# Second token half's norms: sums in four column groups, root and reciprocal on 72 columns, spread back by TensorE

## The chip, the cores and the metric

The kernel runs on one core of a Trainium2 chip. The metric is the device time of one execution in microseconds (us), the median of several runs.

## The reference

One inference step of a two-layer decoder on 512 prompt tokens and 8 x 8 sample tokens, model width 1024. Each layer is an FFN at half weight, a mixer with three head groups (SSD, GLA, dilated attention) and a second FFN; all three and the end of the step begin with an RMS norm over the width:

```python
def rmsnorm(x, w):
    xf = x.astype(jnp.float32)
    y = xf * lax.rsqrt(jnp.mean(xf * xf, axis=-1, keepdims=True) + EPS)
    return (y * w.astype(jnp.float32)).astype(x.dtype)

for l in range(DEPTH):                      # DEPTH = 2
    h = modulate(rmsnorm(x, norm_w[0]), mod[:, 0], mod[:, 1])
    x = x + 0.5 * mod[:, 2] * swiglu(h, ffn1_w_in, ffn1_w_out)
    h = modulate(rmsnorm(x, norm_w[1]), mod[:, 3], mod[:, 4])
    mix, new = token_mixers(h, ...)         # begins with h @ w_in
    x = x + mod[:, 5] * mix
    h = modulate(rmsnorm(x, norm_w[2]), mod[:, 6], mod[:, 7])
    x = x + 0.5 * mod[:, 8] * swiglu(h, ffn2_w_in, ffn2_w_out)
return rmsnorm(x, norm_f)
```

## The kernel before

The residual stream stands in `xT`, transposed: 128 partitions, eight tiles `d` (`DT = 8`) of the width, and 576 token columns (512 prompt tokens, then 64 sample tokens). The columns are worked in two halves of `HALF = 288`. Large products run in a split form: operand and weight are each cut into a high and a low part, and `products` (L347) issues three matmuls for each pair of tiles.

A norm needs, for every token, the sum of squares over all eight tiles and all 128 partitions. ScalarE squares the tiles and VectorE adds them into `rms`; then TensorE multiplies by a matrix of ones, `sum_squares` (L475), which sums over the partitions and leaves every sum in all 128 partitions of a PSUM bank; ScalarE takes the root (`root`, L480) and VectorE the reciprocal in place (`inverse`, L483). From then on `rms` holds one factor for each token in every partition, and VectorE scales the tiles with it (`scale_x`, L832). ScalarE makes the high part of a scaled tile, VectorE the low part (`shift_low`, L836), and TensorE's products wait for the low parts by a count (`h_ready`).

The first half's norm is made while the stage before is still adding its last tiles. The second half's is made inside the stage that uses it: ScalarE in `second_root` (L801), TensorE in `second_sums` (L808), VectorE in `second_inverse` (L813). There are six of them: the mixer and the second FFN of layer 0, all three blocks of layer 1, and the final norm. Each engine runs its instructions in the order in which they are written, and semaphores link the engines (`last_square`, `sumsq`, `root`, `inverse`).

Where they stand on TensorE:

- In an FFN (`ffn_block`, from L1117) the opening units run over the first token half, unit 0 and then unit 1, with eight steps `kt` for each of two sides; `second_sums` stands between unit 0 and unit 1 of the first half. The second half of unit 0 follows unit 1 and waits for VectorE's low parts of that half.
- In the mixer, `first_groups(0)` (L2150) runs two output groups over eight steps, with `second_sums` ahead of the seventh step; `third_group(0)` (L2163) runs one group over eight steps; then `first_groups(1)` needs the second half's low parts.
- In the final stage (L3577) `second_sums` comes first, then the transposes of the five token tiles `t`, eight for each (two groups `c` of four). Those of tiles 0 and 1 need the first half's scaled tiles alone. VectorE scales the first half, makes the second half's reciprocal, copies tiles 0 and 1 out of PSUM (`keep_y`, L3601), scales the second half and copies the rest; ScalarE copies the other half of each tile.

In the mixer ScalarE's part of the norm is written out in place, at L2277 to L2280. `ones`, `ident` (the identity matrix) and `CW = 32` (columns of a group) are constants; `P = 128`.

Of the kernel before, what the change touches and what calls it, by code (L numbers as in the profile page):

```python
# [18 lines left out]
ACT = mybir.ActivationFunctionType  # L19
AX = mybir.AxisListType  # L20

D = 1024
# [6 lines left out]
P = 128  # L29
# [97 lines left out]
def program(nc, A, O):  # L127
    ctx = ExitStack()
    with ctx:
# [10 lines left out]
        def sem(name):  # L140
            if name not in stage_sems:
                stage_sems[name] = stage_ctx.enter_context(nc.semaphore(name))
            return stage_sems[name]
# [325 lines left out]
        def square_half(e, d, h):  # L469
            return e.activation(half(sq[:, d % 2, :], h), half(xT[:, d, :], h), ACT.Square)  # L470
# [4 lines left out]
        def sum_squares(e, h, bank):  # L475
            e.matmul(PS[:, bank, 0:HALF], ones[:], half(rms, h), start=True, stop=False, skip_group_check=True)
            return e.matmul(PS[:, bank, 0:HALF], ones[:], half(sq[:, 1, :], h), start=False, stop=True,
                            skip_group_check=True)

        def root(e, h, bank):  # L480
            return e.activation(half(rms, h), PS[:, bank, 0:HALF], ACT.Sqrt, scale=1.0 / D, bias=epsc[:])
# [312 lines left out]
        def finish_x(e, q, pending, own):  # L794
# [3 lines left out]
            add_second(e, link, m, DT - 1, b, own).then_inc(sem(q + "x_whole"), 1)  # L798
            e.wait_ge(sem(q + "x_whole"), 1)

        def second_root(e, q):  # L801

            e.wait_ge(sem(q + "x_whole"), 1)
            square_half(e, DT - 1, 1).then_inc(sem(q + "last_square"), 1)
            e.wait_ge(sem(q + "sumsq"), 1)
            root(e, 1, 1).then_inc(sem(q + "root"), 1)

        def second_sums(e, q):  # L808

            e.wait_ge(sem(q + "last_square"), 1)  # L810
            sum_squares(e, 1, 1).then_inc(sem(q + "sumsq"), 1)

        def second_inverse(e, q):  # L813

            e.wait_ge(sem(q + "root"), 1)
            inverse(e, 1).then_inc(sem(q + "inverse"), 1)
            e.wait_ge(sem(q + "inverse"), 1)

        def sample_scale(e, link, k, s4):
            link(e.tensor_tensor(s4, xT[:, :, SEQ:T].rearrange("p d (b i) -> p d b i", i=NI),  # L820
# [108 lines left out]
        def ffn_block(l, q, k, m_gate, n0, next_units, pending):  # L929
# [11 lines left out]
            if True:  # L941
# [109 lines left out]
                with nc.Block(no_gpsimd_drain=True) as block:  # L1051
# [58 lines left out]
                    def _(e):  # L1110
# [6 lines left out]
                        for h in range(2):  # L1117
                            for n, w in enumerate((u0, u1)):
                                if h == 0:
                                    e.wait_ge(w_split, n0 + n + 1)  # L1120
                                if n == 1:
                                    for side in range(2):
                                        for kt in range(DT):
                                            ins = plain(w, side, kt, 2 * QW * side, h, 2 + 2 * side + h)
                                    continue
                                order = [*made, *rest] if h == 0 else range(DT)
                                for kt in order:
                                    if h or kt not in made:
                                        e.wait_ge(sem(q + "h_ready"), opened(kt, h) + 2 * h)
                                    for side in range(2):  # L1130
                                        ins = plain(w, side, kt, 2 * QW * side, h, 6 * side + h, order)
                                if h == 1:
                                    ins.then_inc(group_done, 1)
                                elif pending:
                                    second_sums(e, q)
# [608 lines left out]
        for l in range(DEPTH):  # L1744
# [144 lines left out]
            with nc.Block(no_gpsimd_drain=True) as block:  # L1889
# [46 lines left out]
                def _(e):  # L1936
# [226 lines left out]
                    def third_group(h):  # L2163

                        w = [slot_view(x, u_in + 1).rearrange("p (k n) -> p k n", k=DT) for x in (wH, wL)]
                        for kt in range(DT):
                            ins = products(e, [PS[:, bank_of(2) + h, 0:HALF]], [x[:, kt, :] for x in w],
                                           [x_parts(hH, hL, kt)[h]], kt == 0, kt == DT - 1)
                        return ins
# [98 lines left out]
                def _(e):  # L2268
# [8 lines left out]
                            e.wait_ge(sem(q + "x_whole"), 1)  # L2277
                            square_half(e, DT - 1, 1).then_inc(sem(q + "last_square"), 1)
                    e.wait_ge(sem(q + "sumsq"), 1)
                    root(e, 1, 1).then_inc(sem(q + "root"), 1)  # L2280
                    high(0, 1)
                    e.wait_ge(sem(q + "h_sample"), 1)
                    e.activation(samples_of_h(hH), ts.rearrange("p (d t) -> p d t", d=DT), ACT.Copy)\
# [1279 lines left out]
        with ExitStack() as st:  # L3563
            hf, yt = scoped(st, "final", [(DT, T), (NTT, D)])
            with nc.Block() as block:
# [11 lines left out]
                @block.tensor  # L3577
                def _(e):
                    second_sums(e, q)
                    for t in range(NTT):  # L3580
                        n = P if t < NCH else TS
                        if t >= 2:
                            e.wait_ge(sem("y_kept0"), t - 1)
                            e.wait_ge(sem("y_kept1"), t - 1)
                        for c in range(2):
                            for d in range(4):
                                if t in (0, 2):
                                    e.wait_ge(sem(q + "h_ready"), DT * (t // 2) + 4 * c + d + 1)
                                ins = e.transpose(PS[0:n, 2 + 2 * (t % 2) + c, d * P:(d + 1) * P],  # L3589
                                                  hf[:, 4 * c + d, t * P:t * P + n], ident[:])  # L3590
                            ins.then_inc(sem("y_turned"), 1)
# [66 lines left out]
```

## Time and profile before

| | |
|---|---|
| median of 3 runs | 2444.8 us (2440.6 to 2447.88) |
| span of the profiled execution, first to last instruction | 2444.5 us |
| mean granted TensorE clock in it | 0.989 of full speed |
| TensorE busy (matmuls) | 2378.6 us |
| VectorE busy | 1633.2 us |
| ScalarE busy | 1041.9 us |
| second-half norms at (start of VectorE's reciprocal) | 489.33, 842.95, 1257.17, 1685.43, 2036.48, 2429.81 us |

The profile is of one execution. Its times count from the first instruction. In its rows PE is TensorE (PEld its weight loads), DVE is VectorE, ACT is ScalarE; L352 is the line in `products` that issues the split matmuls, whatever stage they belong to. A float32 matmul (not the split kind) shows as two instructions, called passes below. Matmul durations overlap, since the engine is pipelined; the distance from one start to the next tells its pace.

### The profile page before, as it was taken

The page shows a single profiled execution, that of the slowest core. Times are in us where ns is not written, and L with a number is a line of the kernel's source. Part 1 is how long each engine was busy: PE and PEld are TensorE (multiplying, and loading weights), DVE is VectorE, ACT ScalarE, POOL GpSimd, SP SyncE. Part 2 cuts the span into 40 slices and gives each one's busy share as a digit, 9 for nine tenths or more (in the row PEclk, how much of TensorE's full clock was granted, in tenths as well). Part 3 has the DMA queues.
Part 4 walks back from the last instruction along what each step waited for, and adds up shares of the span by engine and source line. Part 5 has one row for each costly group of instructions (what it writes and reads, how often), then busy time and mean ns, then how long its engine had stood idle before and what let it go on. Part 6 is the DMA issues. An engine that isn't in the chain of part 4 may idle for free. (4 is left out here: it accounts for less than half of the span.)

```text
span 2444.5 us, 48393 instructions
## 1 busy us (share of the span) xinstructions
PE 2378.6 (97%) x18999; PEld 2240.0 (92%) x18999; DVE 1633.2 (67%) x2812; ACT 1041.9 (43%) x1723; POOL 11.4 (0%) x43
## 2 busy tenths in 40 slices
PE   7999999999999999999999999999999899999998
PEld 5998999899877999899999989988989789999997
DVE  7872684474877786278478538736668778846854
ACT  5541453242574554145255315414246645523532
POOL 0000000000000000000000000000000000000000
PEclk8999999999998999999999999999999999999998
DMA  8246335532233224623233463365121432333331
GB/s 297 88 127 220 119 103 175 187 92 71 73 122 106 70 74 136 228 89 98 83 87 86 155 199 89 103 226 165 45 91 53 147 99 58 98 89 91 88 88 63
DMA packets 367532, 285.84 MB, mean 117 GB/s; under 512 B 18273, under 2 KB 355479, under 8 KB 366982
## 3 DMA queue, kind: packets, MB, share of 16 engines
q1 hardware_dynamic: 366956, 283.36, 37.5%
q8 instruction: 115, 1.88, 0.3%
q14 instruction: 51, 0.42, 0.1%
q10 hardware_dynamic: 410, 0.18, 0.0%
HBM read 271.71 MB, written 11.79 MB: 116 GB/s over the span
## 5 line engine op out<-in xcount | busy, mean ns | idle before, releaser
L352 PE MATMUL PS<-f_xH,f_wqH 128*128 128x288 f32 x2140 | 635.0, 297 | 3.1 <-issue 3.0
L352 PE MATMUL PS<-f_xL,f_wqH 128*128 128x288 f32 x2140 | 632.2, 295 | 0.0
L352 PE MATMUL PS<-f_xH,f_wqL 128*128 128x288 f32 x2140 | 630.2, 294 | 0.0
L352 PEld LDWEIGHTS PS<-f_xH,f_wqH 128*128 128x128 f32 x2140 | 401.4, 188 | 5.9 <-issue 5.4
L352 PEld LDWEIGHTS PS<-f_xH,f_wqL 128*128 128x128 f32 x2140 | 403.4, 189 | 0.0
L352 PEld LDWEIGHTS PS<-f_xL,f_wqH 128*128 128x128 f32 x2140 | 401.9, 188 | 0.0
L352 PE MATMUL PS<-f_actH,f_wqH 128*128 128x288 f32 x1408 | 321.4, 300 | 1.3 <-DVE f_wqL L1048 1.3
L352 PE MATMUL PS<-f_actL,f_wqH 128*128 128x288 f32 x1408 | 315.6, 296 | 0.0
L352 PE MATMUL PS<-f_actH,f_wqL 128*128 128x288 f32 x1408 | 315.6, 296 | 0.0
L776 DVE SCALAR_TENSOR_TENSOR xT<-PS,modT,xT 128x288 f32<-128x288 f32 (+1 forms) x80 | 41.4, 517 | 359.7 <-PE PS L352 359.5
L352 PEld LDWEIGHTS PS<-f_actH,f_wqH 128*128 128x128 f32 x1408 | 230.8, 189 | 27.0 <-issue 25.0
L352 PEld LDWEIGHTS PS<-f_actL,f_wqH 128*128 128x128 f32 x1408 | 231.4, 189 | 0.2
L352 PEld LDWEIGHTS PS<-f_actH,f_wqL 128*128 128x128 f32 x1408 | 231.5, 189 | 0.0
L352 PE MATMUL PS<-mx_hH,in_wH 128*128 128x288 f32 x768 | 181.5, 308 | 8.2 <-DVE mx_hL L837 8.2
L1044 ACT ACTIVATE f_wqH<-wslot 128x1408 fp32r<-128x1408 f32 x64 | 87.9, 1373 | 203.2 <-PE PS L352 203.2
L352 PE MATMUL PS<-mx_hH,in_wL 128*128 128x288 f32 x768 | 172.7, 296 | 0.0
L352 PE MATMUL PS<-mx_hL,in_wH 128*128 128x288 f32 x768 | 172.3, 296 | 0.0
L1324 ACT ACTIVATE f_snaps<-PS 128x288 f32<-128x288 f32 x228 | 93.2, 409 | 136.7 <-PE PS L352 133.6
L1048 DVE TENSOR_TENSOR f_wqL<-wslot,f_wqH 128x1408 fp32r<-128x1408 f32 x64 | 104.0, 1625 | 55.7 <-ACT f_wqH L1044 54.2
L1483 DVE TENSOR_TENSOR f_wqL<-wslot,f_wqH 128x1536 fp32r<-128x1536 f32 x76 | 133.2, 1752 | 7.3 <-ACT f_wqH L1308 7.3
L352 PEld LDWEIGHTS PS<-mx_hH,in_wH 128*128 128x128 f32 x768 | 125.6, 190 | 12.8 <-issue 6.3
L1330 ACT ACTIVATE f_snaps<-PS 128x288 f32<-128x288 f32 x76 | 31.2, 411 | 236.0 <-PE PS L352 234.1
(562 smaller groups left out, 4282.8 us busy)
## 6 DMA issues: line engine op xcount, KB each, us to landing
wslot<-in_ffn_w_in SPq DMA_DIRECT2D x176, 512.0 KB, 5.0
masks<-in_w_mod SPq DMA_DIRECT2D x42, 1536.0 KB, 6.3
wslot<-in_ffn_w_out SPq DMA_DIRECT2D x64, 384.0 KB, 4.2
wslot<-in_w_in SPq DMA_DIRECT2D x48, 512.0 KB, 4.8
wslot<-in_ffn_w_out SPq DMA_DIRECT2D x64, 320.0 KB, 3.4
setup<-in_w_mod SPq DMA_DIRECT2D x6, 1536.0 KB, 13.3
wslot<-in_w_out SPq DMA_DIRECT2D x16, 512.0 KB, 4.6
dec<-in_cache_attn_k SPq DMA_DIRECT2D x16, 384.0 KB, 4.7
```

The costliest lines, as they stand in the source:

```text
L352: ins = e.matmul(outs[j], w, x_hl[j][part], start=(start and w is wh and part == 0), stop=(stop and w is wl), skip_group_check=True)
L776: return e.scalar_tensor_tensor(out=xd[:, 0:HALF], in0=PS[:, b, 0:HALF], scalar=mod_col(m, d), in1=xd[:, 0:HALF], op0=ALU.mult, op1=ALU.add)
L1044: e.activation(down_w(wqH, n), w_raw(n)[:, 0:HF * P], ACT.Copy).then_inc(w_hi, 1)
L1048: e.tensor_tensor(down_w(wqL, n), w_raw(n)[:, 0:HF * P], down_w(wqH, n).bitcast(F32), ALU.subtract)\
L1324: e.activation(dst, PS[:, bank, 0:HALF], ACT.Copy).then_inc(snap, 1)
L1330: e.activation(sgB, PS[:, unit_set(half, n), 0:HALF], ACT.Silu).then_inc(gate_ready, 1)
L1483: e.tensor_tensor(wqL[:, (3 + a) * QW:7 * QW], w_raw(n)[:, a * QW:4 * QW], wqH[:, (3 + a) * QW:7 * QW].bitcast(F32), ALU.subtract).then_in ...
```

## The change

The sums of the second half are made in four groups. `QH` is 288 x 32 / 128 = 72: group `g` takes the 72 tokens from `g * 72` on and puts their sums into 32 partitions of the bank, `g * 32` to `g * 32 + 31`, with 32 columns of the ones as stationary operand. So root and reciprocal cover 72 columns, each partition group another quarter of the tokens. `second_spread` then brings every quarter back to all partitions: a matmul with one column of the identity, repeated 128 times, as stationary operand picks row `g * 32`. VectorE copies the 288 columns from PSUM into `rms`.

`second_spread` is placed in TensorE's order at three places: in an FFN ahead of step `DT - 3` of unit 1, first side, first half; in the mixer ahead of step `DT // 2` of `third_group(0)`; in the final stage ahead of the first transpose. VectorE's reciprocal stays where it was and is followed by the wait for the spread and by the copy. In the mixer ScalarE's part calls the new `grouped_root`.

```diff
+        QH = HALF * CW // P
+
         def second_root(e, q):
...
             square_half(e, DT - 1, 1).then_inc(sem(q + "last_square"), 1)
+            grouped_root(e, q)
+
+        def grouped_root(e, q):
+
             e.wait_ge(sem(q + "sumsq"), 1)
-            root(e, 1, 1).then_inc(sem(q + "root"), 1)
+            e.activation(rms[:, HALF:HALF + QH], PS[:, 1, 0:QH], ACT.Sqrt, scale=1.0 / D, bias=epsc[:])\
+                .then_inc(sem(q + "root"), 1)
...
             e.wait_ge(sem(q + "last_square"), 1)
-            sum_squares(e, 1, 1).then_inc(sem(q + "sumsq"), 1)
+            for m, v in enumerate((half(rms, 1), half(sq[:, 1, :], 1))):
+                for g in range(P // CW):
+                    ins = e.matmul(PS[g * CW:(g + 1) * CW, 1, 0:QH], ones[:, 0:CW], v[:, g * QH:(g + 1) * QH],
+                                   start=(m == 0), stop=(m == 1), skip_group_check=True)
+            ins.then_inc(sem(q + "sumsq"), 1)
+
+        def second_spread(e, q):
+
+            e.wait_ge(sem(q + "inverse"), 1)
+            for g in range(P // CW):
+                ins = e.matmul(PS[:, 1, g * QH:(g + 1) * QH], ident[:, g * CW:g * CW + 1].to_broadcast([P, P]),
+                               rms[:, HALF:HALF + QH], start=True, stop=True, skip_group_check=True)
+            ins.then_inc(sem(q + "root"), 1)
...
             e.wait_ge(sem(q + "root"), 1)
-            inverse(e, 1).then_inc(sem(q + "inverse"), 1)
-            e.wait_ge(sem(q + "inverse"), 1)
+            e.reciprocal(rms[:, HALF:HALF + QH], rms[:, HALF:HALF + QH]).then_inc(sem(q + "inverse"), 1)
+            e.wait_ge(sem(q + "root"), 2)
+            e.tensor_copy(half(rms, 1), PS[:, 1, 0:HALF]).then_inc(sem(q + "inverse"), 1)
+            e.wait_ge(sem(q + "inverse"), 2)
...
                                         for kt in range(DT):
+                                            if h + side == 0 and kt == DT - 3 and pending:
+                                                second_spread(e, q)
                                             ins = plain(w, side, kt, 2 * QW * side, h, 2 + 2 * side + h)
...
                         for kt in range(DT):
+                            if h == 0 and kt == DT // 2:
+                                second_spread(e, q)
                             ins = products(e, [PS[:, bank_of(2) + h, 0:HALF]], [x[:, kt, :] for x in w],
...
                         for c in range(2):
+                            if t == 0 and c == 0:
+                                second_spread(e, q)
                             for d in range(4):
```

## Rows read from the trace of the kernel before

**Rows 1.** The page's busy times: TensorE, us, share of the span, instructions.

```profile
PE 2378.6 (97%) x18999; PEld 2240.0 (92%) x18999; DVE 1633.2 (67%) x2812; ACT 1041.9 (43%) x1723; POOL 11.4 (0%) x43
```

**Rows 2.** List of waits: who waited for whom, us in total, times, longest.

```profile
PE PS L352 <- DVE mx_hL L837: 8.2, 6, 2.2
```

**Rows 3.** Timeline of TensorE, mixer of layer 0: start us, us, instruction, count, idle before.

```profile
487.63 0.65 PE L476 MATMUL PS<-rms,ones 128*128 128x288 f32 x2
...
488.73 0.29 PE L352 MATMUL PS<-mx_hL,in_wH 128*128 128x288 f32 x1
...
491.76 0.30 PE L352 MATMUL PS<-mx_hH,in_wH 128*128 128x288 f32 x1
...
494.91 0.40 PE L352 MATMUL PS<-mx_hH,in_wH 128*128 128x288 f32 x1 [1.41 <-DVE mx_hL L837]
```

**Rows 4.** Timeline of ScalarE and of VectorE in the same stretch.

```profile
488.80 0.50 ACT L481 ACTIVATE rms<-PS,epsc 128x288 f32<-128x288 f32 x1 [1.84 <-PE PS L477]
...
489.33 1.95 DVE L484 RECIPROCAL rms<-rms 128x288 f32<-128x288 f32 x1 [1.36 <-ACT rms L481]
491.32 0.45 DVE L833 SCALAR_TENSOR_TENSOR mx_tmp<-xT,modA,rms 128x224 f32<-128x224 f32 x1
```

**Rows 5.** Timelines of TensorE and VectorE, second FFN of layer 0.

```profile
844.13 0.30 PE L352 MATMUL PS<-f_xH,u1H 128*128 128x288 f32 x1
...
848.40 0.29 PE L352 MATMUL PS<-f_xH,u1L 128*128 128x288 f32 x1
848.68 0.40 PE L352 MATMUL PS<-f_b12H,u0H 128*128 128x288 f32 x1
...
844.93 0.45 DVE L833 SCALAR_TENSOR_TENSOR f_hf<-xT,modA,rms 128x224 f32<-128x224 f32 x1
```

**Rows 6.** VectorE's groups by shape: count, busy us, mean ns of one, idle before.

```profile
L3454 DVE COPY ssd_out<-PS 128x384 f32<-128x384 f32 x4 | 2.0, 552 | 0.4 <-PE PS L2968 0.4
L2237 DVE COPY gla_in<-PS 128x256 f32<-128x256 f32 x4 | 1.7, 418 | 0.0
L2522 DVE RECIPROCAL small<-small 128x30 f32<-128x30 f32 x2 | 0.7, 340 | 0.1
```

**Rows 7.** Timeline of TensorE, first FFN: two other insertions between products.

```profile
188.94 0.42 PE L352 MATMUL PS<-f_actH,f_wqL 128*128 128x288 f32 x2
189.29 1.50 PE L404 MATMUL PS<-masks,cT 128*32 128x384 f32 x16
...
191.09 0.42 PE L352 MATMUL PS<-f_actL,f_wqH 128*128 128x288 f32 x2
...
257.25 0.75 PE L413 MATMUL PS<-ident,small 128*128 128x36 f32 x6
...
258.18 0.43 PE L352 MATMUL PS<-f_actL,f_wqH 128*128 128x288 f32 x2
```

**Rows 8.** Timelines of TensorE and VectorE, final stage.

```profile
2426.86 0.75 PE L476 MATMUL PS<-rms,ones 128*128 128x288 f32 x2 [1.81 <-ACT squares L470]
...
2428.18 3.51 PE L3589 MATMUL PS<-ident,final 128*128 128x128 f32 x16
...
2429.81 1.94 DVE L484 RECIPROCAL rms<-rms 128x288 f32<-128x288 f32 x1
...
2433.00 3.51 DVE L3597 SCALAR_TENSOR_TENSOR final<-xT,normf,rms 128x288 f32<-128x288 f32 x8
```

**Rows 9.** Stretches: length, busy us (count) of each engine, granted TensorE clock, DMA.

```profile
478.70:480.90 2.20, 0.00 (x0) 0.00 (x0) 1.58 (x4) 0.96 (x2) 0.39 (x4) 1.00 0.02 1
482.10:485.50 3.40, 3.17 (x14) 2.83 (x13) 3.33 (x10) 2.05 (x4) 0.00 (x0) 0.50 0.92 303
...
1675.50:1677.60 2.10, 0.00 (x0) 0.00 (x0) 1.53 (x4) 0.96 (x2) 0.38 (x4) 1.00 0.02 1
1677.70:1681.00 3.30, 2.61 (x18) 2.38 (x18) 3.23 (x10) 1.92 (x4) 0.00 (x0) 1.00 0.65 172
2427.70:2431.00 3.30, 3.30 (x14) 2.51 (x13) 3.30 (x7) 1.04 (x2) 0.00 (x0) 0.50 0.03 7
```

More of the change, by code:

```diff
@@ L2279, in _ @@
                     e.wait_ge(sem(q + "sumsq"), 1)
-                    root(e, 1, 1).then_inc(sem(q + "root"), 1)
+                    grouped_root(e, q)
                     high(0, 1)
```

## The prediction

> **What bounds the kernel now.** I read the page's busy times first: TensorE is busy for 97% of the span [rows 1], so an edit is worth what it does to the order of work on TensorE, and the other engines count only where TensorE waits for them. So next came the list of waits, for the places where a norm holds TensorE up. It has one: the products of the mixers' input projection wait for the low parts that VectorE makes, 8.2 us in all [rows 2]. Then the timeline around each of the six second-half norms: two mixers, three FFNs (the first one, fed by the setup, has no second half of this kind) and the final norm.
>
> In the mixer of layer 0 [rows 3, 4] the reader is to see a chain: sums on TensorE at 487.63, root on ScalarE at 488.80, reciprocal on VectorE from 489.33 for 1.95 us, first scaling at 491.32, and TensorE back at 494.91 after 1.41 us idle, ended by VectorE. All between 491.32 and 494.91 is VectorE work in a row, so whatever moves 491.32 moves TensorE's restart one for one. Layer 1's mixer repeats it, two in all. In an FFN [rows 5] the chain is all but hidden: TensorE's last product of the first half starts at 848.40 and the next at 848.68, where a step is 0.13, so it waits 0.15 us; the three FFNs are alike. In the final stage [rows 8] VectorE is the path: scalings, reciprocal, two copies of transposed tiles, scalings again from 2433.00, and TensorE's transposes hide under its first part.
>
> **Prices.** *Reciprocal over 72 columns.* 30 columns take 0.340 us [rows 6] and 288 take 1.95 [rows 4]: 6.24 ns a column, so 72 take 0.34 + 42 x 0.00624 = 0.60. 1.35 us comes off. *Copy of 288 columns out of PSUM.* 256 take 0.418 and 384 take 0.552 [rows 6]: 0.45. VectorE so works 0.90 us less per norm, but between the two steps it now stands and waits for TensorE, with the whole second-half chain queued behind. *Root.* At most the 0.50 it has [rows 4], less with 72 columns; it isn't on the path after the change, as the places below show.
>
> *Sums.* Before: from 487.63 to the second product after them at 488.73, less one step of 0.13, is 0.97 us [rows 3]; they are four passes of 0.24 (the profile shows a float32 matmul as two passes). After: 16 passes over 32 of the array's columns each, of 72 moving columns. The nearest row has the same 16 passes with 384 columns, put between the same kind of products [rows 7]: the row before it is a pair of products, 0.26, so it starts 0.35 - 0.26 = 0.09 late; from 189.29 to 191.09 is 1.80, less a pair, 1.54; in all 1.62. A pass of 288 columns takes 0.24, so one of 384 takes 0.32; with four groups side by side that is 4 x 0.32 = 1.28, and 0.34 is left for changing over and back. With 72 columns: 4 x 0.06 + 0.34 = 0.58 (between 0.24 without the changeover and 0.97). I take 0.58: TensorE gains 0.39.
>
> The Trainium skill (TensorEngine Tiling, Theoretical Speedup) promises up to four times for 32 columns, though the same page (Tiling Modes, Key Properties) says that changing the tiling mode drains the engine. By the first alone the sums would take 0.24 and the total below would be 5 x 0.34 = 1.7 us less; the row shows the drain, and I go by the row.
>
> *Spread.* Four float32 matmuls with a full 128-column stationary operand each: 8 passes of 72 columns. The nearest row has 6 such passes of 36 columns [rows 7]: from 257.25 to 258.18, less a pair of products, 0.67, and from its first start to its last end 0.75. That is 0.11 a pass, though 36 columns need only 0.03 (0.24 x 36 / 288); so the stationary operand, not the columns, sets the pace, and 72 columns, 0.06, don't change it. 8 passes: 0.67 + 2 x 0.11 = 0.89 of TensorE's time, 0.75 + 0.22 = 0.97 until the result is there. Ends: 8 x 0.06 = 0.48 if columns alone counted, 1.8 at the low clock, where the transposes come 0.21 apart (16 in 3.5 us, the last few faster [rows 8]). TensorE in sum does 0.89 - 0.39 = 0.50 us more per norm.
>
> **Mixers.** Where the spread stands decides. It comes ahead of the fifth of eight steps of the third group: 12 products of the first two groups and 12 of the third lie between the sums and it. In the rows that place is 491.76 [rows 3]; with shorter sums it is 491.37. The small reciprocal is done by about 489.1, so TensorE never waits for it, but VectorE waits 2.3 us for TensorE. The result is there at 491.37 + 0.97 = 492.34; 0.04 to wake (491.28 to 491.32 in [rows 4]), 0.45 copy, 0.04: first scaling at 492.87 instead of 491.32, **+1.55** each. TensorE itself arrives 0.50 later, which only eats into its wait: 1.41 + 1.55 - 0.50 = 2.5 us. Break-even would want the spread to start 1.55 us earlier, at 489.8. Two mixers: **+3.1**.
>
> **FFNs.** The spread stands ahead of the sixth of eight steps, 844.13 in [rows 5], 843.74 after. Result 844.71, copy until 845.20, first scaling 845.24 against 844.93: +0.31. TensorE's own arrival: 848.53 + 0.50 = 849.03 against 848.68, **+0.35**, the later of the two. Three FFNs: **+1.05**. ScalarE's work behind the root starts about a microsecond sooner; it then waits for VectorE as before and gives nothing.
>
> **Final stage.** Here the spread stands ahead of all transposes. Before, 16 of them run beside the first scalings, from 2428.18 to 2431.69 [rows 8]. After, they are queued behind TensorE's wait for the reciprocal, which VectorE begins only at 2429.81 and ends at 2430.41. At the low clock, which this stretch has [rows 9]: spread from 2430.45, 1.7 us, then 12 transposes x 0.21 until the third tile is turned, 2434.95 with its tail; VectorE's second tile copy of 0.69 follows, so scaling begins at 2435.6, not 2433.00: **+2.6**. At the high clock: 2430.45 + 0.89 + 12 x 0.11 + 0.2 = 2432.9, copy until 2433.5, **+0.5**. TensorE stands for 3 us ahead of this (in the trace it was low there after 1.8 us idle [rows 8]), so I take 2.6.
>
> **The clock.** The wait of 2.5 us in each mixer is longer than the 2.2 us that the list of waits has as its longest there [rows 2]. In layer 0 TensorE did nothing from 478.7 to 480.9 and then ran at 0.5, 1.2 GHz, from 482.1 to 485.5; in layer 1 the same idle 2.1 us at 1675.5 left it at 1.0, 2.4 GHz [rows 9]. A low stretch of 3.4 us costs half of it, **1.7**. I take one fall in the two mixers, with none and both as the ends. The Trainium skill (TensorE: Matmul & The Clock Gate, What's actually happening) says that the gate's watch runs on its own time and isn't started by the kernel; that would explain why like gaps end differently here, and no row here speaks against it.
>
> **Sum.** 3.1 + 1.05 + 2.6 + 1.7 = 8.4 us on the profiled execution's span of 2444.5. The median of the runs, 2444.8, lies 0.3 above that span, so I add to it: 2453.2.
>
> **Rivals.** *The clock holds.* No fall behind the longer waits and transposes at 2.4 GHz: 3.1 + 1.05 + 0.5 = 4.7, 2449.5. For it speaks layer 1's unpunished gap, against it that the waits grow and that the final stage is low already. Chance 0.22.
>
> *The spread is paced by its columns.* 0.48 instead of 0.89: mixers +1.14, FFNs about 0, final 1.8 at the low clock, one fall 1.7: 5.8, 2450.6. The row of 36 columns speaks against it. Chance 0.1.
>
> *Not slower: the delay is taken back.* If, after a norm, TensorE's next long wait is timed by something that doesn't move with it (a weight transfer, VectorE's backlog in the mixer), the delays of mixers and FFNs end there. It decides from 1.55 us of such slack on; TensorE does wait again later in a mixer, for split weights. Then only the last stage remains, 0.5 to 2.6, which no run could tell from nothing: 2446.4. Against it: ScalarE and VectorE begin that split only when TensorE has finished a group, so it moves along. Chance 0.08.
>
> *Worse.* Two falls, or one in an FFN as well: 10.1 to 11.8, 2455 to 2456.6. Chance 0.1. The forecast itself, 7 to 9.5 us, has 0.5.
>
> That the change doesn't do what it says I leave out: the waits in the diff force its order.
>
> **How the numbers follow.** A measurement of this kernel can tell about 0.3%, 7.3 us, from no change; the line lies at 2452.1. Above it lie "worse" and 0.44 of the forecast's 0.5, together 0.54. Below it lie the clock rival, the cheap spread, the rest of the forecast and the taken-back delay, 0.46; of the last I give half, 0.04, to a gain, if waits that end sooner than now come with the slack. The range runs from the taken-back delay, 2446.4, to a fall in an FFN besides both mixers, 2456.6; the forecast's own is 2451.8 to 2454.3.
>
> **What will show it.** Right: in a mixer VectorE's reciprocal ends at about 489.1, its copy starts near 492.4, and TensorE's idle time ahead of the first product of the second half is about 2.5 us instead of 1.41. In the final stage all transposes stand behind the spread and the second scalings start 2 to 3 us later. Wrong: spread passes less than 0.08 apart; a copy that starts right after the reciprocal; transposes of the last stage at 0.11; a mixer's delay that is gone by its end.

## The result, and the profile after

The changed kernel took 2457.84 us in the median of 11 runs (2451.84 to 2462.94), the kernel before 2447.02 in the same sitting (11 runs, the three of the table above, with 2444.8, among them). One of these eleven took 3274.87 us, a slow run that the ratio leaves out, and the median of the other ten is 2446.2. The ratio is 1.0042, 95% interval 1.0030 to 1.0054, so the change costs 10.3 us (7.3 to 13.2). The prediction had the direction right, and 8.4 us, which lies inside that interval; but 2457.84 lies above the range's end of 2456.6. Three later sittings of the same kernel gave 2453.52, 2455.62 and 2455.42 us, ratios 1.0037, 1.0049 and 1.0036.

The profiled execution took 2455.34 us, its span is 2453.6. First the page's busy times and, from the list of waits, the line that stood in [rows 2] and a new one (who waited for whom: us in total, times, longest):

```profile
PE 2382.3 (97%) x19119; PEld 2243.8 (91%) x19119; DVE 1628.3 (66%) x2818; ACT 1042.0 (42%) x1723; POOL 11.5 (0%) x43
DVE rms L837 <- PE PS L828: 14.3, 6, 3.2
PE PS L352 <- DVE mx_hL L858: 10.8, 6, 2.5
```

Against [rows 1] TensorE works 3.7 us more and VectorE 4.9 us less: the 0.8 us that VectorE saves in each norm is there, and buys nothing, because VectorE now stands 14.3 us waiting for the spread. In the mixers TensorE's waits for low parts grow from 8.2 to 10.8 us.

Mixer of layer 0: the product ahead of the sums in the kernel before, then timelines of TensorE, ScalarE and VectorE in the changed kernel, as [rows 3, 4]:

```profile
487.50 0.30 PE L352 MATMUL PS<-mx_hH,in_wL 128*128 128x288 f32 x1
```

```profile
486.51 0.29 PE L352 MATMUL PS<-mx_hH,in_wL 128*128 128x288 f32 x1
486.73 0.33 PE L820 MATMUL PS<-rms,ones 128*32 128x72 f32 x8
487.36 0.29 PE L352 MATMUL PS<-mx_hL,in_wH 128*128 128x288 f32 x1
...
490.39 1.01 PE L828 MATMUL PS<-rms,ident 128*128 128x72 f32 x8
...
491.41 0.30 PE L352 MATMUL PS<-mx_hL,in_wH 128*128 128x288 f32 x1
...
495.51 0.40 PE L352 MATMUL PS<-mx_hH,in_wH 128*128 128x288 f32 x1 [2.48 <-DVE mx_hL L858]
487.32 0.32 ACT L812 ACTIVATE rms<-PS,epsc 128x72 f32<-128x72 f32 x1 [0.63 <-PE PS L820]
487.68 0.60 DVE L835 RECIPROCAL rms<-rms 128x72 f32<-128x72 f32 x1
491.43 0.46 DVE L837 COPY rms<-PS 128x288 f32<-128x288 f32 x1 [3.15 <-PE PS L828]
491.93 0.45 DVE L854 SCALAR_TENSOR_TENSOR mx_tmp<-xT,modA,rms 128x224 f32<-128x224 f32 x1
```

The reader sees the reciprocal done at 488.28 and VectorE idle until 491.43. From the sums to the first scaling it was 3.69 us and is 5.20, and from the sums to TensorE's restart 7.28 and 8.78; layer 1 has 7.35 and 8.77. The sums themselves now start 0.22 us behind the product ahead of them (486.51, 486.73), where before it was the usual step of 0.13 (487.50, 487.63). So the whole delay is read from that product: to the restart it was 7.41 us and is 9.00, 1.59 more, and in layer 1 7.48 and 9.00, 1.52 more.

Second FFN of layer 0: the old sums and the second product behind them in the kernel before, then TensorE and VectorE in the changed kernel, as [rows 5]:

```profile
841.06 0.75 PE L476 MATMUL PS<-rms,ones 128*128 128x288 f32 x2
...
842.27 0.29 PE L352 MATMUL PS<-f_xL,u1H 128*128 128x288 f32 x1
```

```profile
841.13 0.33 PE L820 MATMUL PS<-rms,ones 128*32 128x72 f32 x8
843.62 1.01 PE L828 MATMUL PS<-rms,ident 128*128 128x72 f32 x8
848.78 0.29 PE L352 MATMUL PS<-f_xH,u1L 128*128 128x288 f32 x1
848.91 0.40 PE L352 MATMUL PS<-f_b12H,u0H 128*128 128x288 f32 x1
844.67 0.46 DVE L837 COPY rms<-PS 128x288 f32<-128x288 f32 x1 [1.98 <-PE PS L828]
```

From the sums to the second half's first product it was 7.62 us and is 7.78 (here the sums start 0.36 and 0.35 us behind the product ahead of them, so nothing is added there), and TensorE no longer waits there: 848.91 follows 848.78 at the usual step of 0.13. The other two FFNs have 7.77 and 7.76 (7.63 and 7.62 before).

Final stage, VectorE and then TensorE, as [rows 8]:

```profile
2433.14 3.52 DVE L3624 SCALAR_TENSOR_TENSOR final<-xT,normf,rms 128x288 f32<-128x288 f32 x8
2436.57 0.60 DVE L835 RECIPROCAL rms<-rms 128x72 f32<-128x72 f32 x1
2439.24 0.46 DVE L837 COPY rms<-PS 128x288 f32<-128x288 f32 x1 [2.07 <-PE PS L828]
2440.17 0.69 DVE L3631 COPY final<-PS 128x512 f32<-128x512 f32 x1 [0.47 <-PE PS L3616]
2441.80 0.69 DVE L3631 COPY final<-PS 128x512 f32<-128x512 f32 x1 [0.94 <-PE PS L3616]
...
2437.22 1.98 PE L828 MATMUL PS<-rms,ident 128*128 128x72 f32 x8 [3.14 <-DVE rms L835]
2439.00 3.57 PE L3616 MATMUL PS<-ident,final 128*128 128x128 f32 x16
```

All transposes now come after the spread, and VectorE waits for each tile. The second scalings begin at 2442.41, 5.84 us after the reciprocal's start; before it was 3.19 (2429.81 to 2433.00). The stage loses 2.65 us.

The clock, in two stretches right behind the mixers' long waits and in the final stage (columns as in [rows 9]):

```profile
496.80:500.20 3.40, 3.40 (x17) 3.40 (x16) 3.21 (x10) 2.19 (x5) 0.00 (x0) 0.50 0.02 5
1694.90:1698.30 3.40, 3.40 (x17) 3.40 (x16) 3.40 (x11) 2.19 (x6) 0.00 (x0) 0.50 0.00 0
2435.60:2442.40 6.80, 5.17 (x24) 4.99 (x24) 3.32 (x7) 0.60 (x1) 0.00 (x0) 0.50 0.00 1
```

So the places read in the profile give 1.59 + 1.52 (mixers) + 0.16 + 0.14 + 0.14 (FFNs) + 2.65 = 6.2 us. That leaves about 4 of the 10.3, and the runs below were made for these 4. (The expectations below count the mixers from the sums, 1.50 and 1.42, and so have 6.0.)

### The profile page after: what moved, and what is told of

The parts are those of the page before. It is cut to its first block and busy times, and to the rows that moved or that the text cites. A ratio compares the mean times of both kernels' runs of the same rounds, so it can differ in the third digit from the quotient of the medians.

```text
span 2453.6 us, 48641 instructions
## 1 busy us (share of the span) xinstructions
PE 2382.3 (97%) x19119; PEld 2243.8 (91%) x19119; DVE 1628.3 (66%) x2818; ACT 1042.0 (42%) x1723; POOL 11.5 (0%) x43
## 5 line engine op out<-in xcount | busy, mean ns | idle before, releaser
L352 PE MATMUL PS<-mx_hH,in_wH 128*128 128x288 f32 x768 | 182.3, 309 | 10.8 <-DVE mx_hL L858 10.8
```

The source lines that it names most:

```text
L352: ins = e.matmul(outs[j], w, x_hl[j][part], start=(start and w is wh and part == 0), stop=(stop and w is wl), skip_group_check=True)
```

## The experiments

Every run stands beside the kernel before on the same chip; "us" of a ratio is the ratio less one, times 2446.

**The three parts, each alone.** A norm outside the named part is made as before:

```diff
         def second_sums(e, q):
...
+            if q[0] not in NEW:          # 'm' mixers, 'f' FFNs, 'o' final stage
+                sum_squares(e, 1, 1).then_inc(sem(q + "sumsq"), 1)
+                return
```

and so in the root, the spread and the reciprocal.

> The grouped norm at the two mixers alone; FFNs and final norm as before. Theory (place and clock): in each mixer TensorE's wait ahead of the second half grows from 1.4 to 2.5 us and the first scaling comes 1.5 us later after the sums; a longer wait is mostly followed by a low stretch of 3.4 us, 1.6 us lost, so 2 x (1.5 + 1.6) = 6.2 us more than before, ratio 1.0025. Rival (the falls in the profile were chance): 3.0 us, 1.0012, and no low stretch right behind these waits. Rival (delay taken back later in the mixer): under 1 us.

> The grouped norm at the final norm alone. Theory: the transposes queue behind the spread at the low clock, second scalings start 2.6 us later, 2.6 us more than before, ratio 1.0011. Rival (the clock in that stretch is chance): 0.5 us, 1.0002. Nothing else in the profile moves.

> The grouped norm at the three FFNs alone. Theory: TensorE's wait of 0.15 us there takes up part of its 0.3 us of added work, so 3 x 0.16 = 0.5 us more, ratio 1.0002, not to be told from before. Rival (what the profile doesn't explain of the 10 us sits here): 2 us or more, ratio above 1.0008.

Mixers: 1.0021 (1.0009 to 1.0032), 5.1 us. The wait is 2.49 and 2.50 us, and behind layer 1's there is a low stretch, behind layer 0's none. Final stage: 1.0002 (0.9992 to 1.0013), 0.5 us. FFNs: 0.9998 (0.9984 to 1.0011). The mixers come between theory (6.2) and rival (3.0), and the interval of 2.2 to 7.8 excludes neither. The final stage's profile shows the whole delay, with the second scalings 5.83 us behind the reciprocal's start:

```profile
2430.33 0.59 DVE L848 RECIPROCAL rms<-rms 128x72 f32<-128x72 f32 x1
...
2436.16 3.51 DVE L3637 SCALAR_TENSOR_TENSOR final<-xT,normf,rms 128x288 f32<-128x288 f32 x8
```

but 0.5 us (-2.0 to 3.2) neither confirms 2.6 nor refutes it. The parts sum to 5.1 us, with some 5 either way; the whole is 10.3. That hints at a cost that only the whole has, without showing one.

**The mixer's second wait filled with matmuls.** Ten matmuls of the ones (20 passes) into a free bank keep TensorE at work in the wait:

```diff
                     third_group(0)
+                    warm(e, 7, 10)
                     first_groups(1)
```

> The changed kernel with ten float32 matmuls of 128 columns put between the third group and the second half in the mixers, where TensorE waits; their output is not used. Theory (the longer wait brings the clock down): no low stretch behind these waits, 3.2 us less than the changed kernel, so about 7 us over before, ratio 1.0029. Rival (the falls have another cause, or were chance): as the changed kernel, 10 us over before, 1.0042, with low stretches near the same places.

```profile
493.56 2.39 PE L863 MATMUL PS<-ones 128*128 128x128 f32 x20
496.20 0.40 PE L352 MATMUL PS<-mx_hH,in_wH 128*128 128x288 f32 x1 [0.25 <-DVE mx_hL L858]
```

The wait is down to 0.25 us, from sums to restart it is still 8.78, and no low stretch follows in either mixer. The ratio is 1.0045 (1.0029 to 1.0060), 11.0 us: by the time rather the rival, though the interval just reaches the theory's 1.0029. In the profile each mixer now has its low stretch ahead of the second half, behind the 2.2 us wait for the first products (481.5 to 484.9, 1676.1 to 1679.6).

**The whole again, and its place in the mixer moved.** The spread goes from the middle of the third group to ahead of the last step of the first two groups:

```diff
                             if h == 0 and kt == DT - 2:
                                 second_sums(e, q)
+                            if h == 0 and kt == DT - 1:
+                                second_spread(e, q)
...
-                            if h == 0 and kt == DT // 2:
-                                second_spread(e, q)
```

> The changed kernel itself, timed beside its variants on one chip. The three parts alone were 3.2 us (mixers), 0.4 (final stage) and -1.1 (FFNs) against the kernel before, 2.5 us in sum; the whole was 10.3, with intervals of about 3 us on each. If the parts add up, this comes near 1.0015 of the kernel before; if the whole costs more than its parts, it stays at 1.003 to 1.0054. By the instruction path alone (two mixers 1.5 us each, three FFNs 0.16, final stage 2.6) it would be 6.1 us, 1.0025, and whatever lies above that is time at the low clock: the mean granted clock of its executions was 0.9871, that of the kernel before 0.9891.

> The changed kernel with the spread of both mixers moved from the middle of the third group to ahead of the eighth step of the first two groups, 1.6 us earlier than now. Theory (the place of the spread costs VectorE's start, and the longer idle gap brings the low clock): the spread starts near 488.7, the copy near 489.7, the first scaling near 490.2, before the 491.32 of the kernel before; the idle gap ahead of the second half falls from 2.5 us to about 1; it is 5 to 7 us faster than the changed kernel. Rival (the time is in the FFNs and the final stage, or spread over the run): TensorE now waits for the reciprocal in the middle of its products, and the time stays within 2 us of the changed kernel.

The whole again: 1.0037 (1.0024 to 1.0050), 9.0 us. Its parts add up to 1.0021 by their ratios (the 1.0015 above should read 1.0010 for its 2.5 us), with 0.0020 either way, so that the whole costs more than its parts is not shown. With the early spread: 1.0020 (1.0010 to 1.0030), 4.9 us. Timelines of TensorE and then of VectorE, layer 0:

```profile
488.63 1.08 PE L828 MATMUL PS<-rms,ident 128*128 128x72 f32 x8 [0.25 <-DVE rms L835]
...
493.83 0.40 PE L352 MATMUL PS<-mx_hH,in_wH 128*128 128x288 f32 x1
490.24 0.45 DVE L854 SCALAR_TENSOR_TENSOR mx_tmp<-xT,modA,rms 128x224 f32<-128x224 f32 x1
```

The sums stand at 486.93, so the first scaling comes 3.31 us after them (before 3.69) and the restart 6.90 in both mixers (before 7.28 and 7.35). TensorE now waits 0.25 us for the reciprocal, and its wait ahead of the second half is down to 0.28 us (493.42, the product before, to 493.83, less a step). Moving the spread gave back 2 x 1.88 = 3.8 us in the profile and 4.2 by the ratios (some 4 either way): the place of the spread is what the mixers cost. The expected 5 to 7 us held one more low stretch.

**Another order in the final stage, and the best of both.** TensorE turns the first tile ahead of the spread, and VectorE copies that tile before it waits:

```diff
-                            if t == 0 and c == 0:
+                            if t == 1 and c == 0:
                                 second_spread(e, q)
...
-                    second_inverse(e, q)
-                    for t in range(2):
-                        keep_y(t)
+                    e.wait_ge(sem(q + "root"), 1)
+                    e.reciprocal(rms[:, HALF:HALF + QH], rms[:, HALF:HALF + QH]).then_inc(sem(q + "inverse"), 1)
+                    keep_y(0)
+                    e.wait_ge(sem(q + "root"), 2)
+                    e.tensor_copy(half(rms, 1), PS[:, 1, 0:HALF]).then_inc(sem(q + "inverse"), 1)
+                    keep_y(1)
+                    e.wait_ge(sem(q + "inverse"), 2)
                     scaled(1)
```

> The changed kernel with another order in the final stage: TensorE turns the first tile before the spread, and VectorE copies that tile before it waits for the spread. Theory (2.6 us of the change is the transposes that queue behind the spread): the second scalings start near 2440 instead of 2442.4, and the time falls by 2 to 3 us. Rival (the final stage alone measured only 0.4 us): the time falls by under 1 us.

> New norm in the mixers and the final stage alone, with the early spread and the other order of the final stage; the FFNs as before. Theory: 0.7 to 1.1 us gained in each mixer and up to 1 us in the final stage, 1 to 3 us below the kernel before, ratio 0.999 to 0.9995, at the edge of what can be told. Rival (the whole costs more than its parts wherever the spread stands): 2 us or more above it.

From the reciprocal's start to the second scalings it is 4.14 us instead of 5.84:

```profile
2438.75 0.59 DVE L3636 RECIPROCAL rms<-rms 128x72 f32<-128x72 f32 x1
2439.26 0.63 DVE L3631 COPY final<-PS 128x512 f32<-128x512 f32 x1
2441.42 0.46 DVE L3639 COPY rms<-PS 128x288 f32<-128x288 f32 x1 [1.53 <-PE PS L828]
...
2442.89 3.52 DVE L3624 SCALAR_TENSOR_TENSOR final<-xT,normf,rms 128x288 f32<-128x288 f32 x8
```

The gain of 1.7 us is real in the profile and less than the 2 to 3 expected, since the spread still takes 2 us at the low clock. By time it isn't told: 1.0033 (1.0022 to 1.0043) against 1.0037. The best of both, with old FFNs, has 6.90 us in both mixers and 0.94 us lost in the final stage, and 1.0003 (0.9993 to 1.0012): no change that can be told. So with the spread in these places, and without the FFNs, the change costs little or nothing, and the 1 to 3 us of gain that were expected don't show.

**Both long waits of the mixers filled,** in the changed kernel and in the kernel before (five matmuls in its second wait):

```diff
+                    warm(e, 7, 9)
                     first_groups(0)
...
                     third_group(0)
+                    warm(e, 7, 10)
                     first_groups(1)
```

**The spread still later,** behind the third group's last step, in the changed kernel; and the changed kernel a third time:

```diff
                             ins = products(e, [PS[:, bank_of(2) + h, 0:HALF]], [x[:, kt, :] for x in w],
                                            [x_parts(hH, hL, kt)[h]], kt == 0, kt == DT - 1)
+                            if h == 0 and kt == DT - 1:
+                                second_spread(e, q)
```

> The changed kernel, timed once more beside the kernel before, because its two sittings gave 10.3 and 9.0 us over it where the terms that the profile shows give 6.0 (two mixers 1.50 and 1.42, three FFNs 0.16, the final stage 2.64) and one more low stretch in the mixers 1.7, together 7.7. By the terms it comes near 1.0031; a cost that the terms don't hold keeps it at 1.0037 or more.

> The changed kernel with plain matmuls of the ones in both long waits of each mixer, 18 passes (about 2.1 us) in the wait ahead of the first products and 20 in the one ahead of the second half. In the profiles so far a low stretch of 3.4 us began within 2.5 us behind one of these two waits in every one of the changed kernel's mixers. Theory (the waits bring the low clock, and each stretch costs 1.7 us): no low stretch begins in either mixer, and the time is 3 to 3.5 us below the changed kernel's. Rival (the low stretches come anyway and only pick their place): the time stays within 1 us of the changed kernel's, with low stretches elsewhere, or later in the mixers.

> The kernel before with plain matmuls of the ones in the same two waits, 18 passes in the first and 10 in the second (1.41 us). Theory: the one low stretch of its mixers (behind the first wait) is gone, 1.7 us faster, ratio 0.9993. Rival: no difference.

> The changed kernel with the mixers' spread behind the last step of the third group instead of ahead of its fifth: 12 products of 0.133 us, 1.60 us later. Theory (TensorE's restart follows the place of the spread one for one, and nothing later in the mixer takes the delay back): from the sums to the restart 10.4 us instead of 8.77, the wait about 4.1, and 3.2 us more than the changed kernel. Rival (the mixer's later waits take the delay back): the restart moves, the time doesn't.

The stretches of both mixers, first with both waits filled, then of the changed kernel:

```profile
480.00:505.00 25.00, 24.27 (x197) 23.47 (x198) 18.22 (x42) 11.47 (x21) 0.25 (x4) 1.00 0.54 159
1680.00:1705.00 25.00, 23.84 (x194) 22.84 (x193) 17.53 (x41) 9.61 (x20) 0.38 (x4) 1.00 0.51 160
```

```profile
480.00:505.00 25.00, 21.17 (x156) 20.37 (x157) 17.36 (x40) 10.44 (x20) 0.00 (x0) 0.93 0.53 159
1680.00:1705.00 25.00, 21.84 (x163) 21.00 (x162) 16.53 (x39) 10.57 (x19) 0.00 (x0) 0.93 0.51 159
```

Filled, both mixers run at 1.00 throughout, and so they do in the profile of the kernel before with its waits filled; four profiles of the changed kernel have seven low stretches in eight mixers. So the matmuls do hold the clock there. But the time stays: 1.0042 (1.0030 to 1.0055) against 1.0049 (1.0031 to 1.0067) of the changed kernel, and 0.9999 (0.9990 to 1.0008) in the kernel before. The theories wanted 3 and 1.7 us less. No run excludes them by itself, since each comparison has 2 to 5 us either way, but all three fillings come out on the rival's side. The changed kernel's third sitting, 12.0 us, lies above the 7.7 of its terms, and its interval just reaches them (7.6).

The late spread does what the working says, from the sums at 489.39 to the restart 10.36 us:

```profile
489.39 0.33 PE L820 MATMUL PS<-rms,ones 128*32 128x72 f32 x8
...
494.63 1.01 PE L828 MATMUL PS<-rms,ident 128*128 128x72 f32 x8
...
499.75 0.61 PE L352 MATMUL PS<-mx_hH,in_wH 128*128 128x288 f32 x1 [4.11 <-DVE mx_hL L858]
```

1.58 us more in each mixer, 1.6 expected. Its time is 1.0072 (1.0060 to 1.0084), 17.6 us, so it costs 5.6 us more than the changed kernel beside it by the ratios and 8.0 by the medians, where 3.2 were expected (which lies within the some 5 us either way). Late against early spread, 1.0072 against 1.0020, is clear of noise. In the late spread's profile the two mixers hold 17.0 us of low stretches (482.4 to 489.2, 499.5 to 502.9, 1690.7 to 1694.2, 1707.8 to 1711.2), where the kernel before has one of 3.4.

**What the clock costs over all executions.** Each execution has its mean granted clock on record; its span times one less that clock is taken here as the time that the low level cost. Means in us (kernels before: their own sittings):

| kernel | lost to the clock | the rest of the span |
|---|---|---|
| before, 4 groups of 17 to 29 | 25.9 to 27.7 | 2417.3 to 2418.0 |
| changed, 4 sittings | 31.7, 27.5, 32.3, 30.3 | 2424.3, 2425.1, 2423.3, 2423.8 |
| changed, both waits filled | 29.0 | 2425.3 |
| before, both waits filled | 24.0 | 2419.4 |
| changed, early spread | 28.0 | 2420.7 |
| changed, late spread | 34.9 | 2426.9 |
| before, 20 matmuls at the start (below) | 30.8 | 2414.8 |

The changed kernel loses some 4.0 us more to the clock than the one before (1.3, 6.4 and 2.6 in the three sittings that have both), and the rest of its span is 6.4 longer. Filling the waits, beside the unfilled kernels of the same sitting, takes 3.3 and 1.9 us off the first column and adds 2.0 and 1.7 to the second; why, these runs don't tell. The split is a rough one. Time at the low clock is counted as lost whether or not it made the execution longer: the last row has 3.1 us more in the first column than the kernel before beside it (27.7), and its time is the same. And one execution of the mixers alone shows a mean clock of 0.940, by this sum 147 us lost, and took 2451.21 us like the others, which show 0.985 to 0.991.

**Two waits for transfers, and code loads.** In all four profiles of the changed kernel TensorE waits 1.7 to 2.1 us for modulation weights near 1655 (0.43 in the kernel before; 0.41 to 0.65 in the parts alone, 0.46 in the best of both), and in three of them 1.0 to 1.2 us for cached keys near 1925 (before: none). TensorE's timeline in the changed kernel:

```profile
1657.02 1.50 PE L404 MATMUL PS<-masks,cT 128*32 128x384 f32 x16 [1.78 <-DMA masks<-in_w_mod]
...
1925.46 0.66 PE L3011 MATMUL PS<-ident,dec 128*128 128x128 f32 x4 [1.04 <-DMA dec<-in_cache_attn_k]
```

The weight transfer of the first of these rows, from its issue to its landing (packets, MB and share of the instruction queue; issue, KB, us to landing), in the changed kernel and in the one before:

```profile
q8 instruction: 1, 0.02, 0.8%
...
masks<-in_w_mod SPq DMA_DIRECT2D x1, 1536.0 KB, 7.4
```

```profile
q1 hardware_dynamic: 924, 2.21, 93.8%
issues: line engine op xcount, KB each, median us to landing
masks<-in_w_mod SPq DMA_DIRECT2D x1, 1536.0 KB, 6.1
```

A packet of 16 KB on the instruction queue falls into the first, and it takes 7.4 us instead of 6.1. Over the transfers of this kind between 1600 and 1655 in the 17 profiles of this study, those with such a packet 0.8 to 5.2 us after the issue mostly take 6.7 to 7.7 us, those with none, or one from 5.4 us on, mostly 6.0 to 6.5 (one of 8.7 without a packet, with both waits filled, and one of 7.9 with a packet after 5.8 us don't fit). The Trainium skill (Runtime: NRT & Kernel Launch, Instruction fetch mechanics) says that a sequencer draws its code in 16 KiB blocks over a DMA queue of its own, and calls the cost mostly hidden; the size agrees, and here the cost isn't hidden from the transfer beside it. The change adds 120 matmuls and as many weight loads, so its blocks are due at other places. To test that, matmuls of the ones at the very start, while TensorE waits for its first operand, move them again:

```diff
+                e.wait_ge(s_masks, 3)
+                for _ in range(30):          # 20 in the kernel before
+                    e.matmul(PS[:, 7, 0:P], ones[:], ones[:], start=True, stop=True, skip_group_check=True)
                 e.wait_ge(s_masks, N_MASKS)
```

> The changed kernel itself, for comparison on the same chip: 9 to 12 us over the kernel before, with the waits of 1.7 to 1.9 us for the modulation weights near 1655 and 1.0 to 1.2 us for the cached keys near 1925.

> The changed kernel with 30 matmuls of the ones more at the very start, where TensorE waits for its first operand anyway. They add nothing to the path but move the points at which code is loaded about 13 us ahead in layer 1 (10 such matmuls moved them by 4.1 us in an earlier run, 19 by 8.3). Theory (the change's added instructions move a code load into the modulation weights' transfer and another one into the issue of the cached keys' loads): the transfer takes 6.0 to 6.3 us again, the wait is back near 0.45, the wait for cached keys is gone, and 2.5 us of the changed kernel's time go. Rival (the transfers are slow for another reason, such as their start): both waits stay, and the time too.

> The kernel before with 20 such matmuls more at the start, so that the code load that follows the modulation weights' transfer in layer 1 falls about 8.6 us earlier, into that transfer. Theory: the transfer takes 7.1 to 7.5 us instead of 6.1, TensorE's wait near 1655 grows from 0.43 to 1.7 or so, and the kernel before is 1.3 us slower with no change of its norms. Rival: the transfer keeps its 6.1 us.

The changed kernel itself gave 1.0036 (1.0023 to 1.0048), 8.8 us, with waits of 2.06 us for the modulation weights and, against the expectation, of only 0.32 for the cached keys.

With the 30 matmuls the same transfer (the one behind the first load of the mixer's weights) is issued at 1661.16, no packet falls into it (the one that did now comes 5.0 us ahead of the issue, 9.6 earlier where 13 were expected), it takes 6.2 us, and TensorE's wait for it is back at 0.52:

```profile
1667.36 1.50 PE L404 MATMUL PS<-masks,cT 128*32 128x384 f32 x16 [0.52 <-DMA masks<-in_w_mod]
```

The wait for cached keys is gone too. The time is the same, though: 1.0039 (1.0022 to 1.0056) against 1.0036, so the 2.5 us that the theory gives back are not seen, and some 5 us either way can't exclude them. The two columns of the table above don't decide it: the rest of its span is 2420.8 us, 3.0 shorter than the 2423.8 beside it, and it loses 34.4 us to the clock, 4.1 more, with an added low stretch from 24.2 to 27.6. But such matmuls at the start of the kernel before move 3 us between the columns as well (2.8 off the rest, 3.1 more lost), with no gain in time. In the kernel before the packet moved 1.2 us past the landing (1654.2; transfer 1646.79 to 1653.0), so that run leaves its own question open; a wait of 1.3 us for cached keys came up instead, and the time is 0.9998 (0.9987 to 1.0008). The transfer ahead of that one did get a packet, 1.3 us after its issue at 1636.38, and took 6.9 us; in the kernel before it has its packet at 5.6 and takes 6.1.

So code loads do bear on which transfer is slow. That they make the changed kernel slower is not shown: over all waits for modulation weights the list has 4.9 us before and 5.7, 3.6, 4.6 and 5.2 after. Only the wait for cached keys, 0.9 us as a mean of four profiles, is new on balance, and with 20 matmuls at its start the kernel before has one of 1.3 as well, at an unchanged time.

## Why the prediction was right, and where it failed

- *Sums.* Predicted 0.58 us, measured 0.59 in the mixer when the late start is counted in, as the prediction's row does (486.51 to 487.36, less two steps of 0.13). Four groups side by side need 0.24 by their columns, so the changeover costs 0.35, for 0.34 predicted. The Trainium skill (TensorEngine Tiling, Tiling Modes, Key Properties) says that a change of the tiling mode drains the engine; the 0.35 agrees with that, and the factor of four alone (0.24) would have been wrong.
- *Spread.* Predicted 0.89 and 0.97 until the result; measured 0.89 (490.39 to 491.41, less a step) and 1.00 (copy at 491.43). The row with 36 columns was the right one, and the rival of a spread paced by its columns is out.
- *Reciprocal, copy.* 0.60 and 0.46, as predicted (0.60, 0.45).
- *Mixers.* Predicted 2 x 1.55, measured 1.59 and 1.52, wait 2.48 for 2.5. (VectorE's work from the first scaling to the restart is not quite "in a row": it holds a wait of 0.34 us for ScalarE, which moves along.) That the delay isn't taken back later is shown by the early and the late spread: between them the restart moves 2 x 3.46 = 6.9 us and the time 12.7 (some 4 either way).
- *FFNs.* Predicted 3 x 0.35, measured 0.16, 0.14 and 0.14. The mis-sized term is TensorE's added work: 0.50 + 0.89 - 1.08 = 0.31 instead of 0.50, all read from the start of the sums. The old sums cost 1.08 here (841.06 to 842.27, less a step) and not the 0.97 read in the mixer, and the new ones 0.50 (841.13 to 841.76, less a step), since both kernels have the same gap ahead of them. 0.15 of the 0.31 takes the place of the old wait, as the prediction had it, and 0.16 is left.
- *Final stage.* Predicted 2.6, measured 2.65 in the profile, by the steps given: transposes behind the spread at the low clock. (Its "third tile" is the third group of four transposes, half of the second tile; the twelve counted are right.) The stage alone by time: not told from nothing.
- *Clock.* This term looks too small. I took one low stretch, 1.7 us. In the profiles of the changed kernel the mixers hold 2, 2, 2 and 1, before 1, so about one more, as said; but over all executions the clock costs 4.0 us more, of which the longer final stage, already in its term at the low clock, holds some 1.3. That leaves 2.7 for 1.7, by a split that can be off by as much as the 1.0 between them. The late spread points the same way: its waits are 3.2 us longer in all, and it loses 34.9 us where the changed kernel beside it loses 32.3. Where the other low stretches come from is open; those of the mixers alone can be filled with no gain that can be told.
- *Not in the sum:* the wait for cached keys, about 0.9 us in the profiles; no run shows that the time falls without it.
- *Base.* This step failed: "The median of the runs, 2444.8, lies 0.3 above that span, so I add to it". The profiled execution after took 1.7 us more than its span; with the same around it the profiled execution before took 2446.2. The ten runs of the kernel before (without the one of 3274.87) have that median too, 2446.2, and later sittings 2445.2 to 2446.8, so the median of the first three was 1.4 us low. The sum made against 2446.2 gives 2454.6, and the range then ends at 2458.0, above the 2457.84 measured. Of the 4.6 us between 2453.2 and 2457.84, 1.4 are this base and 3.2 the increment (11.6 by the medians, against 8.4); by the ratio the increment is 10.3, and 8.4 lies within the interval of every sitting, so its error isn't clear of noise.
- *Range.* Its upper end held one more mechanism, but nothing for the scatter of a median of few runs: the changed kernel's own four medians span 4.3 us. Three of them lie in the range; the first, 2457.84, is the highest and doesn't. That is chance as much as a failing of the mechanism.

By the terms as measured: 3.1 + 0.4 + 2.65 + 2.7 + 0.9 = 9.8 us, inside every interval of the whole (7.3 to 13.2, 5.9 to 12.2, 7.6 to 16.4, 5.6 to 11.7). The 3.1 is shown by runs that move the spread; the 2.65 and 0.4 stand in the profiles, too small to be told by time; the 2.7 and 0.9 are argued.

## What to carry to other kernels

A shorter instruction on a waiting chain is worth nothing if its result must make a second trip over an engine that runs in order: the place of that trip among the queued work (here 1.55 us after the break-even) decides, and it can be counted before building. Moving it 2 us ahead took about half of the whole loss away (9.0 to 4.9 us), and the trace of before already allowed one to reckon that. When a forecast is added to a median of three runs, put their scatter into the range. When an instruction's price is read from its own start, look at the gap ahead of it too: here 0.09 us of the changeover in the mixer stood there.

## What the runs showed of the hardware

- A block of code (16 KB on the instruction queue) that falls into a 1536 KB issue of weights mostly makes it land 0.6 to 1.6 us later, 7.4 instead of 6.1 in the case above and 6.2 again with the block moved out. Added instructions move these points through the whole program.
- Matmuls in TensorE's long waits held the clock at 1.00 through both mixers, and no run was faster for it by anything that could be told.
- 16 passes over 32 of the array's columns each, put between full-width products, cost 0.35 us beyond their moving columns, of which 0.09 stand ahead of the first pass; a full-width stationary operand sets 0.11 us a pass, with 36 columns or 72.
